# Expert outputs of three groups kept in DRAM and fetched per token, in place of scatter by matmul

**Profiler page.** The page is one execution under the profiler, slowest core; times in us unless marked ns, Lnnn a source line. Parts: engine busy times, 40 slices in busy tenths (PEclk is TensorE's granted clock), DMA queues, the critical chain, the costliest instruction groups (busy, mean ns, idle before and its releaser), DMA issues.

```text
span 1175.5 us, 14618 instructions
## 1 busy us (share of the span) xinstructions
PE 1081.4 (92%) x5448; PEld 905.2 (77%) x5448; DVE 925.0 (79%) x843; ACT 695.5 (59%) x611; POOL 258.2 (22%) x144
## 2 busy tenths in 40 slices
PE   2899999898999999999969989999799999999995
PEld 2897885776887887878748887988588878788784
DVE  6788575566989989899855687585779898998988
ACT  3644465444767776667645453444467776677665
POOL 0875343210003003030002377442000030300300
PEclk9999999897999999999979999999999999999998
DMA  9857787471988988889845656656449898898981
GB/s 386 350 235 302 309 318 305 177 286 39 374 329 314 360 326 335 324 321 363 313 161 195 272 227 257 259 202 236 179 175 369 316 329 337 322 372 304 338 335 57
DMA packets 46838, 332.21 MB, mean 283 GB/s; under 512 B 5184, under 2 KB 5440, under 8 KB 7104
## 3 DMA queue, kind: packets, MB, share of 16 engines
q1 hardware_dynamic: 46784, 331.48, 73.8%
HBM read 330.41 MB, written 1.05 MB: 282 GB/s over the span
## 4 chain that ended last, share of the span: by engine, by line
PE 71%; DVE 12%; issue 8%; ACT 5%; POOL 2%; DMA 1%; DVEq 0%; SPq 0%; ACTq 0%; POOLq 0%
PE ps L586 22%; PE ps L391 20%; PE ps L608 11%; PE ps L413 8%; DVE w_low L283 3%; PE ps L520 3%; ACT w_high L277 2%; DMA ring<-stream_dram 1%; PE ps L595 1%; PE ps L486 1%; POOL ada_acc L1014 1%; DVE ada_acc L1099 1%; PE ps L370 1%; POOL area L1025 1%; PE ps L538 1%
## 5 line engine op out<-in xcount | busy, mean ns | idle before, releaser
L283 DVE TENSOR_TENSOR w_low<-ring,w_high 128x2048 fp32r<-128x2048 f32 x262 | 623.7, 2396 | 122.3 <-ACT w_high L277 120.2
L277 ACT CAST w_high<-ring 128x2048 fp32r<-128x2048 f32 x262 | 499.5, 1913 | 210.6 <-PE ps L391 67.7
L1014 POOL TENSOR_TENSOR ada_acc<-ada_acc,ring 128x1024 f32<-128x1024 f32 x40 | 113.1, 2829 | 298.5 <-DVE ada_acc L1099 147.3
L586 PE MATMUL ps<-w_high,h_high 128*128 128x512 f32 x512 | 161.1, 396 | 2.3 <-DVE w_low L283 1.6
L586 PE MATMUL ps<-w_low,h_high 128*128 128x512 f32 x512 | 158.2, 390 | 0.0
L586 PE MATMUL ps<-w_high,h_low 128*128 128x512 f32 x512 | 157.9, 390 | 0.0
L1060 POOL TENSOR_TENSOR x<-x,scratch 128x512 f32<-128x512 f32 x12 | 15.4, 1304 | 505.5 <-DVE scratch L1433 505.5
L586 PEld LDWEIGHTS ps<-w_high,h_low 128*128 128x128 f32 x512 | 96.1, 188 | 20.5
L586 PEld LDWEIGHTS ps<-w_low,h_high 128*128 128x128 f32 x512 | 96.1, 188 | 20.4
L586 PEld LDWEIGHTS ps<-w_high,h_high 128*128 128x128 f32 x512 | 93.5, 188 | 22.8 <-DVE w_low L283 2.4
L413 PE MATMUL ps<-h_high,w_high 128*128 128x256 f32 x320 | 91.3, 285 | 3.7 <-ACT area L776 3.7
(11 more groups left out here) (198 smaller groups left out, 1516.6 us busy)
## 6 DMA issues: line engine op xcount, KB each, us to landing
ring<-stream_dram SPq DMA_DIRECT2D x310, 1024.0 KB, 5.7
rows<-gate_bias_dram SPq DMA_DIRECT2D x4, 512.0 KB, 8.7
x<-x_dram SPq DMA_DIRECT2D x1, 1024.0 KB, 7.1
out_dram<-xn SPq DMA_DIRECT2D x2, 512.0 KB, 2.6
area<-decay_dist_dram SPq DMA_DIRECT2D x1, 512.0 KB, 13.4
rows<-final_g_dram SPq DMA_DIRECT2D x1, 512.0 KB, 4.9
const<-const_dram SPq DMA_DIRECT2D x1, 384.0 KB, 12.6
area<-mix_w_dram SPq DMA_DIRECT2D x1, 256.0 KB, 4.2
```

Of the source, the lines that this page charges most:

```text
L277: act.copy(w_high[:, m % SPLIT], ring[:, n % RING]).then_inc(high_ready, 1)
L283: dve.tensor_tensor(w_low[:, m % SPLIT], ring[:, n % RING], w_high[:, m % SPLIT].bitcast(F32), ALU.subtract).then_inc(low_ready, 1)
L586: last = pe.matmul(ps[:, 2 * (e % 2) + h, :], a[:, k, 0:P], w[:, m % SPLIT, kc, h * 512:(h + 1) * 512], start=(k == 0 and i == 0), stop=(k ...
L1014: pool.tensor_tensor(acc, acc, ring[:, ADA_OF[job, kp] % RING, 1, :], ALU.add).then_inc(ada_pool, 1)
```

**Old kernel.**

| | before |
|---|---|
| time, median of 3 | 1176.45 us |
| span of the profiled execution | 1175.5 us |
| TensorE busy | 1081.4 us (92%) |
| VectorE busy | 925.0 us (79%) |
| ScalarE busy | 695.5 us (59%) |
| GpSimd busy | 258.2 us (22%) |
| DMA, mean over the span | 283 GB/s |

**Task.**

```python
def _grouped_moe(h, router_w, router_b, w_gate_up, w_down):
    ...
    scores = jax.nn.sigmoid((t @ router_w).astype(jnp.float32))
    biased = scores + router_b.astype(jnp.float32)
    grp_top = lax.top_k(biased.reshape(-1, N_GROUPS, EXPERTS_PER_GROUP), TOP_K)[0]
    grp_sel = jnp.argmax(jnp.sum(grp_top, axis=-1), axis=-1)
    in_grp = (jnp.arange(N_EXPERTS) // EXPERTS_PER_GROUP)[None, :] == grp_sel[:, None]
    _, top_idx = lax.top_k(jnp.where(in_grp, biased, -jnp.inf), TOP_K)
    ...
    y = jnp.zeros_like(t)
    for e in range(N_EXPERTS):
        gu = t @ w_gate_up[e]
        hid = jax.nn.silu(gu[:, :D_EXPERT]) * gu[:, D_EXPERT:]
        y = y + gates[:, e:e + 1] * (hid @ w_down[e])
    return y.reshape(bsz, seq, d)

def reference(...):
    ...
        h = _rmsnorm(x, norm_g[i, 1]) * (1 + sc2) + sh2
        x = x + g2 * _grouped_moe(h, router_w, router_b, moe_w_gate_up[i], moe_w_down[i])
    return _rmsnorm(x, final_g)
```

**Patch.** After each of the first three groups ScalarE copies the output from PSUM to `scratch` and stores it to a DRAM tensor, 128 slots a group. VectorE works out for every token the row of its output in that tensor, or a row outside it for tokens of the last group and those past the 128th. During the last group GpSimd gathers these rows by an indirect DMA into a zeroed buffer, multiplies them with the gate row and adds them to `x`. Only the last group is scattered by matmuls; the selection is transposed for it alone. The last group's code, which was the last turn of a loop, now stands by itself.

```diff
-                def scatter(g):
-                    pe.wait_ge(y_ready, g * 2 + (2 * GROUPS * layer + 2))
-                    pe.wait_ge(sel_t_s, g + (GROUPS * layer + 1))
-                    scatter_products(scattered)
-
-                def group(g, first):
+                def group(g, first, last_group=False):
...
-                            if s == 4:
-                                pe.wait_ge(banks_free, g + (5 * layer + 1))
+                            if s == 4 and first:
+                                pe.wait_ge(banks_free, 2 * layer + 1)
                             up(e, j, s)
                         else:
+                            if s == 8 and not first:
+                                pe.wait_ge(y_copied, g * 2 + (2 * (GROUPS - 1) * layer))
                             down(e, j, s)
-                        if s == 0 and not first:
-                            scatter(g - 1)
...
+                        if s == 4 and last_group:
                             for t in range(TT):
                                 last = pe.transpose(ps[:, 7, t * P:(t + 1) * P], sel[:, t, :], ident)
                             last.then_inc(sel_turned, 1)
...
                 group(0, True)
-                with pe.Fori(1, GROUPS) as g:
+                with pe.Fori(1, GROUPS - 1) as g:
                     group(g, False)
-                scatter(GROUPS - 1)
+                group(GROUPS - 1, False, True)
+                pe.wait_ge(y_ready, 2 * layer + 2)
+                pe.wait_ge(sel_t_s, layer + 1)
+                scatter_products(scattered)
...
+                def keep_output(g, h):
+
+                    if h == 0:
+                        act.wait_ge(y_stored, g * 16 + (16 * (GROUPS - 1) * layer + 16))
+                    act.copy(scratch[:, h, :], ps[:, 4 + h, :]).then_inc(y_copied, 1)
+
+                def store_output(g):
+
+                    act.wait_ge(y_copied, g * 2 + (y_base + 2))
+                    act.dma_start(y_kept[layer][bass.ds(g * P, P), :],
+                                  scratch[:, :, :].rearrange("p h n -> p (h n)")).then_inc(y_stored, 16)
+
+                def group(g, first, last_group=False):
                     for s in range(MOE_GRAN):
-                        if s == 0 and not first:
-                            take_output(g - 1)
                         split_high(act, m0 + s + LEAD, g)
+                        if s in (1, 2) and not first:
+                            keep_output(g - 1, s - 1)
+                        if s == 2 and not first:
+                            store_output(g - 1)
...
             def add_outputs(layer):
 
-                base = 4 * (GROUPS - 1) * layer
-                with pool.Fori(0, GROUPS - 1) as g:
-                    for i in range(4):
-                        t, cols = i // 2, slice((i % 2) * 512, (i % 2 + 1) * 512)
-                        pool.wait_ge(scatter_term, g * 4 + (base + i + 1))
-                        pool.tensor_tensor(x[:, t, cols], x[:, t, cols], term(i), ALU.add).then_inc(x_added, 1)
+                row = GATE_ROW[layer, G2]
+                pool.wait_ge(logits_done, layer + 1)
+                pool.memset(y_back[:, :, :], 0.0).then_inc(back_zeroed, 1)
+                pool.wait_ge(back_zeroed, layer + 1)
+                pool.wait_ge(back_known, layer + 1)
+                pool.wait_ge(y_stored, 16 * (GROUPS - 1) * (layer + 1) + 16)
+                for t in range(TT):
+                    pool.indirect_dma_start(
+                        out=y_back[:, t, :], out_offset=None, in_=y_kept[layer][:, :],
+                        in_offset=bass.IndirectOffsetOnAxis(ap=back_i[:, t:t + 1], axis=0),
+                        bounds_check=(GROUPS - 1) * P - 1, oob_is_err=False).then_inc(y_back_s, 16)
+                pool.wait_ge(y_back_s, 16 * TT * (layer + 1))
+                for t in range(TT):
+                    pool.tensor_tensor(y_back[:, t, :], y_back[:, t, :], rows[:, row, :], ALU.mult).then_inc(back_scaled, 1)
+                for t in range(TT):
+                    pool.wait_ge(back_scaled, TT * layer + t + 1)
+                    pool.tensor_tensor(x[:, t, :], x[:, t, :], y_back[:, t, :], ALU.add).then_inc(x_added, 1)
...
+            def find_way_back(layer):
+
+                slots = slot_of[:, :, 0:GROUPS - 1]
+                rt12, rt13 = (rt[:, i, 0:TT * (GROUPS - 1)].rearrange("p (t g) -> p t g", t=TT) for i in (12, 13))
+                link(dve.tensor_scalar(rt12, slots, -0.5, None, ALU.is_gt))
+                tt(rt13, slots, back_base[:, :].unsqueeze(1).to_broadcast([P, TT, GROUPS - 1]), ALU.add)
+                tt(rt13, rt13, rt12, ALU.mult)
+                link(dve.tensor_reduce(rt[:, 12, 0:TT], rt13, AX_X, ALU.add))
+                dve.tensor_scalar(back_i[:, :], rt[:, 12, 0:TT], NOWHERE, None, ALU.add).then_inc(back_known, 1)
...
-                def scale_scattered(g):
-
-                    dve.wait_ge(x_added, g * 4 + (4 * (GROUPS - 1) * layer + 1))
-                    for i, bank in enumerate((6, 7, 2, 3)):
-                        dve.wait_ge(scattered, g * 4 + (4 * GROUPS * layer + i + 1))
-                        ins = dve.tensor_tensor(term(i), ps[:, bank, :], rows[:, row, (i % 2) * 512:(i % 2 + 1) * 512], ALU.mult)
-                        ins.then_inc(scatter_term, 1)
-                    dve.wait_ge(scatter_term, g * 4 + (4 * (GROUPS - 1) * layer + 4))
-                    dve.sem_inc(banks_free, 1)
-
-                def group(g, first):
+                def group(g, first, last_group=False):
                     for s in range(MOE_GRAN):
-                        if s == 0 and not first:
-                            take_output(g - 1)
                         split_low(dve, m0 + s + LEAD, g)
-                        if s == 1 and not first:
-                            scale_scattered(g - 1)
...
+                        if s == 5 and first:
+                            find_way_back(layer)
```

More of the change, by code:

```diff
@@ L118, in trunk_kernel @@
 def trunk_kernel(nc: bass.Bass, stream: bass.AP, x_in: bass.AP, small_in: bass.AP, const_in: bass.AP, decay_in: bass.AP,
-                 gate_bias: bass.AP, final_g: bass.AP, mix_w: bass.AP, mix_b: bass.AP, out: bass.AP):
+                 gate_bias: bass.AP, final_g: bass.AP, mix_w: bass.AP, mix_b: bass.AP, out: bass.AP, y_kept: list):
     with ExitStack() as ctx:
@@ L162, in trunk_kernel @@
         over_i = sb("over_i", [1, 2], I32)
+        back_base = sb("back_base", [P, GROUPS - 1])
+        back_i = sb("back_i", [P, TT], I32)
         done_mark = sb("done_mark", [P, 4])
@@ L208, in trunk_kernel @@
         y_high, y_low = h_high[:, :, P:SEQ], h_low[:, :, P:SEQ]
+        y_back = area[:, 0:2048].rearrange("p (t n) -> p t n", t=TT)
         hid = area[:, 4096:5120].rearrange("p (b n) -> p b n", b=2)
@@ L254, in trunk_kernel @@
         y_high_s, y_ready = sem("y_high_s"), sem("y_ready")
-        scattered, scatter_term, x_added, banks_free = sem("scattered"), sem("scatter_term"), sem("x_added"), sem("banks_free")
+        y_copied, y_stored, back_known, back_zeroed, y_back_s = (sem("y_copied"), sem("y_stored"), sem("back_known"), sem("back_zeroed"),
+                                                                 sem("y_back_landed"))
+        scattered, back_scaled, x_added, banks_free = sem("scattered"), sem("back_scaled"), sem("x_added"), sem("banks_free")
         ov = [{n: sem(f"over{layer}_{n}") for n in ("w", "used", "silu", "hid", "turned", "t_act", "y_high", "y_low", "sel_turned",
@@ L647, in experts @@
                 flag = pe.value_load(over_i[0:1, 0:1], min_val=0, max_val=1)
-                pe.wait_ge(banks_free, 5 * (layer + 1))
+                pe.wait_ge(banks_free, 2 * (layer + 1))
                 with pe.If(flag > 0):
@@ L891, in take_output @@
                         act.copy(y_high[:, 4 * h:4 * h + 4, :], bank_of(4 + h)).then_inc(y_high_s, 1)
-                def group(g, first):
+                y_base = 2 * (GROUPS - 1) * layer
+                def keep_output(g, h):
[7 more added lines that the diff above has]
+                def group(g, first, last_group=False):
                     for s in range(MOE_GRAN):
-                        if s == 0 and not first:
-                            take_output(g - 1)
                         split_high(act, m0 + s + LEAD, g)
+                        if s in (1, 2) and not first:
+                            keep_output(g - 1, s - 1)
+                        if s == 2 and not first:
+                            store_output(g - 1)
                         if s in (3, 7, 13, 19):
@@ L905, in group @@
                             act.copy(piece_high[:, e % 2, :], ps[:, 6, :]).then_inc(hid_high, 1)
-                        if s == 4:
-                            act.wait_ge(sel_turned, g + (GROUPS * layer + 1))
+                        if s == 4 and last_group:
+                            act.wait_ge(sel_turned, layer + 1)
```

(42 more changed lines are left out.)

**Outcome.** The edit hardly moved the run time (-0.41%).

The kernel after took 1172.06 us, the median of 4 runs (1170.14 to 1172.69), against 1176.6 us of the kernel before on the same chip (the median of 4 runs, 1176.05 to 1178.1). The ratio of the two is 0.9959, with a 95% interval of 0.9945 to 0.9973: a gain of 4.5 us where 15 were forecast.

A forecast was written before the change was run, and what follows sets the result against it. The prediction took TensorE to set the pace inside an expert group, busy 74.24 of 75.60 us. Its terms, 17.4 won less 2.6 lost, gave 15 us and a time of 1161.5 us, range 1155 to 1171.

The forecast's parts named there:

- What leaving out the scatter gives at a boundary: At each of three group boundaries per layer, TensorE wins 2.9 us: 8.7 a layer, 17 for both.
- What GpSimd's passes take back: In each layer's last group, two multiplies and two adds, about 10.5 us, delay VectorE some 3 us; 1 us reaches TensorE.
- a stretch of 0.8 us for a split: In the last group, each VectorE weight split beside GpSimd's passes lengthens by 0.8 us, delaying VectorE by some 3 us.
- VectorE's index operations and GpSimd's memset: Five small VectorE index operations and one GpSimd memset, costing perhaps 0.3 us.
- the stores and the gather stay off the path: ScalarE's 0.5 MB stores fit at a DMA share of about 0.94; the gather has most of a group to land.
- The strongest rival of the forecast: Stores and gather starve the weight ring; ScalarE's splits wait 3 us at every boundary and for the gather: 1181 us; slower, chance 0.10.

**Why the prediction was wrong.**

The direction was right and the cause of the gain too. The size was not: 4.5 us measured, 15 forecast, and the time of 1172.06 us lay just above the range that ended at 1171. Step by step:

**What leaving out the scatter gives at a boundary was forecast as 2.9 us and measured as 3.6.** The period of a middle group fell from 75.6 to 72.0 us, six times 3.6 for the two layers, 21.5 us against the 17.4 forecast. This miss hid a part of the next one. I had counted 2.2 us of scatter products and waiting and 0.22 us of transposes in full, and of TensorE's idle time behind them only half a microsecond. TensorE's idle time in a period fell from 1.4 to 0.4 us. VectorE's scalings and remainders and GpSimd's adds all left the boundary at once; no run shows how much of that idle time each had caused.

**What GpSimd's passes take back was forecast as 1 us in a layer and measured as 5.55. This is the step that failed, and the main cause of the measured outcome.** The fetched rows are scaled and added in four GpSimd passes of 128x1024 in the last group. With them left out and all else kept, the last group fell from 77.63 to 72.08 us in the first layer and the kernel took 1157.24 us. With four such passes put into the kernel before, and nothing else, it took 1190.27 us instead of 1176.24. With nine GpSimd memsets in their place, which keep it busy longer but read nothing, it took 1176.67: what holds up VectorE's weight splits, its subtractions with two SBUF operands, is GpSimd's reading of SBUF beside them.

Three mistakes went into my 1 us. First, I priced a pass at 2.6 us, a total of 10.5, from two half-width adds that ran while VectorE read PSUM; beside the splits the four passes took 17 us. The trace of the kernel before had the right row, the next two adds of the same width and kind, which ran beside splits:

```profile
445.82 6.62 POOL L1060 TENSOR_TENSOR x<-x,area 128x512 f32<-128x512 f32 x2
```

They took 6.62 us where the pair ahead of them, beside VectorE's reads of PSUM, took 2.57. Second, I took a stretch of 0.8 us for a split from the 6.11 us that two splits needed beside these half-width adds. A split beside a pass waits for about one whole pass, so passes of double width cost it double: the longest single split took 3.38 us beside the half-width adds and 4.5 beside the full-width passes, against 2.29 alone, and three in a row took 11.95 us in place of 6.70. Third, I let TensorE's lead of two granules absorb two thirds. It couldn't: VectorE has 2.3 us of split for every 2.7 us of TensorE's work, six splits lost 6.8 us together (11.95 + 8.23 against twice 6.70), and TensorE waited 5.0 us for splits in that group, against 0.8 in the kernel before.

**VectorE's index operations and GpSimd's memset were forecast at 0.3 us a layer, about what was measured.** Once a group VectorE copies the gates of its slots (`slot_gates`), and these copies mark the same place in both kernels. From the first group's copy to the second's the kernel after needs 59.82 us in the first layer, the kernel before 59.41: 0.4 us more. In the second layer the chain that ended last runs through the index operations.

**That the stores and the gather stay off the path was right.** With the gather left out the kernel took 1171.83 us, with the stores left out as well 1172.32; a store lengthened a period by 0.1 us, and with both kept but the passes left out the last group was as short as the others. The strongest rival of the forecast, a ring that runs dry because DMA engines at a share of 0.90 get more to do, did not come about: the share was 0.93 in the middle periods, and 0.96 in the last group of the kernel without the passes.

**The sum.** Inside the expert groups it closes: 21.5 us won at the boundaries, 11.1 lost to the passes and 0.8 to the index operations leave 9.6. Measured from the first to the last copy of the gates in a layer, before needs 286.2 us and after 281.4 (294.72 to 576.17 and 865.20 to 1146.62 us), 9.5 us less in both layers. The profile's total is only 5.0 us less. The rest, 4.5 us, is outside this stretch, and I had put nothing there: 0.5 and 1.1 us at the ends of the first and second layer, 1.0 us between them, 1.8 us in the landing of the output, 0.1 us ahead of the first group. Most of this stays open.

- The 0.5 us, the 1.0 us and 0.7 of the 1.1 us are not shown to come of the change. In both layers of the kernel after TensorE's granted clock fell at the last scatter: at the end of the second it was 0.70 of full speed in the stretch from 1155 to 1160 us, between the levels of 1.2 and 2.4 GHz, with products 0.43 us apart, where before it stood at 1.00 from 1160 to 1165 us and they were 0.23 us apart. TensorE had waited 2.59 us for VectorE ahead of the scatter in both. In the kernel without the gather the end of the first layer and the stretch between the layers were as quick as before (13.1 us from the gates to the last add), and in the one without the passes the last scatter had its products 0.23 us apart.
- The other 0.4 us at the end of the second layer stands in all five kernels with the change, just behind VectorE's last add. Its cause is open.
- So is that of the landing: the program's last wait, for the output to reach DRAM, was 2.3 us in the kernel before and its two variants and 3.8 to 4.4 us in all five with the change, also in the one that neither stores nor gathers.

**What to carry to other kernels.**

Work handed to GpSimd is not off the path because GpSimd has time. Where VectorE streams operations with two SBUF operands near TensorE's pace, each GpSimd pass that reads SBUF is paid on both engines; price it at its whole length on VectorE's side too, and set that against VectorE's slack in that very stretch, not against the mean of the span. The price of a contended operation must come from a row in which the same kinds of operation, of the same size, run side by side: adds of half the width understated it here by half for each split.

**What the runs showed of the hardware.**

- GpSimd's passes with two SBUF operands and VectorE's splits with two hold each other up: 17.05 us for four passes that take 2.40 us each alone, 11.95 us for three splits that take 6.70. The wait comes in whole instructions: two comparisons ended 0.08 us behind the ends of two passes.
- GpSimd's memsets leave the splits alone (6.67 us for three), but the choice of tokens, a comparison with one SBUF tensor operand, took 1.09 us instead of 0.47 beside them, and 4.16 us beside the multiplies.
- VectorE's product with one operand in PSUM took 0.73 us beside GpSimd's passes, as without them.
- A fetch of up to 128 rows of 4 KB by index (1.60 MB in four fetches) kept GpSimd busy 1.7 to 2.8 us and landed in a median of 10.1 us, and VectorE's splits kept their 2.29 us meanwhile.
